# Delta-net inverse levels: the level mask moves from GpSimd copies of the lower block to VectorE's move of the first product

## The chip, the cores and the metric

The kernel runs on one core of one Trainium2 chip. The metric is the device time of one execution in microseconds (us); lower is better. The time of the kernel before is 3520.67 us, the median of three runs (3517.77, 3520.88, 3520.67).

## The reference, cut to what matters

The kernel is one inference step of a two-layer decoder trunk: layer 0 is a recurrent mixer (an RG-LRU and four gated DeltaNet heads), layer 1 a sparse attention, each followed by an MLP. The change lies in the DeltaNet part of layer 0. For each chunk of tokens and each head it needs the solution of a unit lower triangular system:

```python
kb = k * beta[..., None]
lmat = jnp.where(strict, jnp.einsum('bhnid,bhnjd->bhnij', kb, k) * decay, 0.0)
amat = lmat + jnp.eye(C, dtype=f32)
rhs = jnp.concatenate([v * beta[..., None], kb * jnp.exp(gc)[..., None]], axis=-1)
sol = lax.linalg.triangular_solve(amat, rhs, left_side=True, lower=True, unit_diagonal=True)
u, w = sol[..., :DV], sol[..., DV:]
...
def step(S, inp):
    vnew = u_i - w_i @ S
    o = qg_i @ S + a_i @ vnew
    S = S * gl_i + kd_i.T @ vnew
```

There are 1024 prompt tokens and 32 sample tokens. The kernel takes the prompt in eight pieces of 128 tokens and the 32 sample tokens as a ninth, small piece, and inverts the matrix of each piece explicitly.

## The kernel before, in words

All engines run hand-written streams, and each engine takes its instructions in the order in which they are written; semaphores are the only link between them. The DeltaNet stage has one tile of 128 x 4 x 128 numbers (four heads side by side) for each intermediate. `dn["lt"]` is the lower block transposed, `dn["lm"]` the lower block, `dn["xi"]` and `dn["xti"]` the inverse so far and its transpose, both double buffered.

The inverse is built by doubling the size of the solved diagonal blocks. Its start (blocks of 2) is made by VectorE: `first_xt` (L2115, L2116) from `lt`, and `first_x` (L2122, L2123) from `lm`. Then come six levels l = 0 to 5. Level l needs the part of the lower block that links neighbouring solved blocks:

- GpSimd has made `lo0` to `lo5`, six masked copies of `lm` (`level_parts`, L1234), two buffers of each.
- TensorE: `level_y(c, l)` (L1426) multiplies `lo{l}` with `xti` into PSUM bank 3.
- ScalarE: `y_copy(c, l)` (L1789) moves this first product from PSUM to `yy` in SBUF.
- TensorE: `level_x(c, l)` multiplies `xi` and `yy` into bank 5 (L1441) and, but for the last level, `yy` and `xi` into bank 4 (L1445).
- VectorE: `level_xt` (L2133) subtracts bank 5 from `xti`, and `level_xi` (L2142) bank 4 from `xi`.

A loop over c runs through the prompt pieces. Between the levels of piece c, the streams have other work written in: the preparation of piece c+1 and the state update of piece c-1. On TensorE these are `key_state`(c-1) (L1454) and `gates`(c+1) (L1366, L1368) between `level_y` and `level_x` of level 0, `betas` (L1376) and `new_values` (L1461) at level 1, `keys_t` and `outputs` at level 2, `values_t`, `key_key` (L1399) and `state_step` (L1476) at level 3, `lower` (L1415) at level 4, `key_query` (L1406) at level 5. On VectorE the order in one turn of the loop is

```python
right_side(c - 1)                      # L2147
level_xt(c, 0); level_xi(c, 0); decay(c + 1)                          # L2065
level_xt(c, 1); level_xi(c, 1); key_gate(c + 1)                       # L2076, L2078
level_xt(c, 2); level_xi(c, 2); decay_beta(c + 1); query_gate(c + 1)  # L2093, L2088
level_xt(c, 3); level_xi(c, 3); lower_t(c + 1); first_xt(c + 1)       # L2100, L2115, L2116
level_xt(c, 4); level_xi(c, 4); state(c - 1); first_x(c + 1)          # L2155, L2122, L2123
level_xt(c, 5); attention(c + 1)                                      # L2106
```

ScalarE makes the six `y_copy` moves of a piece between its exponentials and scaled copies; it also makes `lm` (`lower_copy`, L1784), once a piece.

Of the kernel before, what the change touches and what calls it, by code (L numbers as in the profile page):

```python
# [78 lines left out]
def dn_constants():  # L79

    c = np.zeros((C_N, P, P), np.float32)
    i = np.arange(P)
    row, col = i[:, None], i[None, :]
    c[C_IDENT] = row == col
    c[C_ONES] = 1.0
    c[C_UPPER] = np.where(row <= col, 0.0, MASKED)
    c[C_STRICT] = row < col

    def level(b):
        return (row // (2 * b) == col // (2 * b)) & (row // b % 2 == 1) & (col // b % 2 == 0)  # L90

    c[C_NEG1] = -1.0 * level(1)
    c[C_NEG1T] = -1.0 * level(1).T
    for l in range(LEVELS):
        c[C_LEVEL + l] = level(2 << l)
    for h in range(DN_H):
        c[C_SELB + h, h, :] = 1.0
        c[C_SELG + h, 32 + h, :] = 1.0
    same = row // DEC_SEQ == col // DEC_SEQ
    c[C_UPPER_S] = np.where(same & (row <= col), 0.0, MASKED)  # L100
    c[C_STRICT_S] = same & (row < col)
    c[C_STRIP, :, 64] = 1.0
    c[C_COLS, :, 0:DEC_BATCH] = row // DEC_SEQ == np.arange(DEC_BATCH)[None, :]
    return np.ascontiguousarray(c.transpose(1, 0, 2))
# [81 lines left out]
def build(nc, A, O):  # L186

    ctx = ExitStack()
    with ctx:
# [69 lines left out]
        TAIL = M0 + 16 * ROW  # L259
        names = ["egb", "dec", "decb", "lt", "lm", "yy", "rr", "vn"]  # L260
        names += [n for n in ("attn", "vb", "qg", "kbg") for _ in range(2)] + ["xi", "st", "xi"]
        names += [n for n in ["xti"] + [f"lo{l}" for l in range(LEVELS)] for _ in range(2)]
        dn = {}
        for k, n in enumerate(names):
            dn.setdefault(n, []).append(at(f"dn_{n}_{k}", [P, DN_H, P], F32, G0 + HB * k))
# [22 lines left out]
        def quad(bank):  # L288
            return ps[:, bank, :].rearrange("p (h n) -> p h n", h=4)
# [17 lines left out]
        def out_dma(eng, dst, src):  # L307
# [6 lines left out]
            "x_spilled x_back0 x_back1 uc0 conv_done tail_mm tail_sb gate_w ri_mm ri_read rg_exp rg_m2 rg_sqrt rg_gelu ht_mm ht_sb "  # L314
            "cn_sq cn_mm cn_sqrt cn_out rg_done rows_a rows_exp rows_b wax_zero "
            "pe_col pe_bc pe_bcb pe_qk decb_r xt0_r gl_r pe_kk pe_kt pe_vt pe_l pe_y pe_x pe_ks pe_vn pe_o pe_ds "
            "cn_rec cn_bc pe_xi xi_sb egb_r cols_r dec_r dec_e kd_r vb_r lm_r y_sb vn_r o_st kbg_r qg_r attn_r lt_r x0_r x_sb rr_r st_r lo_r "
            "state_out s0_in kdm_r s0_out silu_z mix_h mix_l seam y_r y_mm y_act y_dve hu_r hsq_r hh_r hl_r").split()}
        SHARED_N = {("mlp", 0): 1, ("mlp", 1): 3}

# [858 lines left out]
        @block.gpsimd  # L1179
        def _(pool):  # L1180
            own = Chain(pool, pool_chain)
            pool.memset(eps_col, EPS).then_inc(w_split, 1)
            pool.memset(one_col, 1.0).then_inc(w_split, 1)

            own.then(pool.memset(ident[:, :], 0.0))
            own.then(pool.affine_select(out=ident[:, :], in_=ident[:, :], compare_op=ALU.not_equal, fill=1.0, base=0,
                                        pattern=[[-1, P]], channel_multiplier=1))
            own.did(pool.memset(ones[:, :], 1.0))
            pool.drain().then_inc(const_in, 1)

            def split(kts, extra=0):
                def body(j, off):
                    pool.wait_ge(w_loaded[j % 2], 16 * (j // 2 + 1 + extra) + off * 8)
                    pool.wait_ge(mm_out, j + off + 1)
                    n = kts * P
                    pool.tensor_tensor(w_hi[:, j % 2, 0:n], w_raw[:, j % 2, 0:n], ones[:, 0:1].to_broadcast([P, n]),  # L1196
                                       ALU.mult).then_inc(w_hi_done, 1)
                    pool.wait_ge(w_hi_done, j + off + 1)
                    pool.tensor_tensor(w_lo[:, j % 2, 0:n], w_raw[:, j % 2, 0:n], w_hi[:, j % 2, 0:n].bitcast(F32),  # L1199
                                       ALU.subtract).then_inc(w_split, 1)  # L1200
                return body


            extra = {0: 0, 1: 0}

            def split_units(first, count, per, kts):
                units(pool, first, count, per,
                      lambda j, off: split(kts, extra[j % 2])(j, off))

            def mlp_split(l):  # L1210
                first = FIRST[f"mlp{l}"]
                with pool.Fori(0, FF_CHUNKS) as c:
                    for q in range(12):
                        split(KT if q < FT else FT, extra[(first + q) % 2])(first + q, c * 12)

            end_phase(pool, "pool")
            split_units(FIRST["rec_in"], 24, 2, KT)
            extra[0] += 1
            split_units(FIRST["rec_in"] + 24, 1, 1, KT)

            pool.wait_ge(mm_out, 2 + U_REC_IN)
            pool.memset(wax[:, :, :, :], 0.0).then_inc(S["wax_zero"], 1)
            end_phase(pool, "pool")
            end_phase(pool, "pool")
            own.then(pool.memset(rows[:, :], 0.0))
            own.then(pool.memset(dn["st"][:, :, :], 0.0))
            end_phase(pool, "pool")
            end_phase(pool, "pool")

            def level_parts(c):  # L1230
                w, levels = (P, LEVELS) if c < QB else (SMP, 1)
                pool.wait_ge(S["lm_r"], c + 1)
                for l in range(levels):
                    pool.tensor_tensor(dn[f"lo{l}"][c % 2][0:w, :, 0:w], dn["lm"][0:w, :, 0:w],  # L1234
                                       cst[0:w, C_LEVEL + l:C_LEVEL + l + 1, 0:w].to_broadcast([w, DN_H, w]),
                                       ALU.mult).then_inc(S["lo_r"], 1)

            for c in range(QB + 1):
                level_parts(c)
            end_phase(pool, "pool")  # L1240
            split_units(FIRST["rec_out"], U_REC_OUT, 2, KT)
            mlp_split(0)
            rest_of_pool(pool, split_units, mlp_split)
# [3 lines left out]
        def _(pe):  # L1247
# [169 lines left out]

            def level_y(c, l):
                _, w = span_of(c)
                pe.wait_ge(S["lo_r"], c * LEVELS + l + 1)  # L1420
                if l:
                    pe.wait_ge(S["x_sb"], c * LEVELS + l)
                else:
                    pe.wait_ge(S["xt0_r"], c + 1)
                for h in range(DN_H):
                    mm = pe.matmul(quad(3)[0:w, h, 0:w], dn[f"lo{l}"][c % 2][0:w, h, 0:w], dn["xti"][c % 2][0:w, h, 0:w],  # L1426
                                   start=True, stop=True)
                mm.then_inc(S["pe_y"], 1)

# [162 lines left out]
        def _(act):  # L1592
# [186 lines left out]
            def lower_copy(c):  # L1779
                w = width_of(c)  # L1780
                act.wait_ge(S["pe_l"], c + 1)
                if c:
                    act.wait_ge(S["lo_r"], c * LEVELS)
                act.activation(dn["lm"][0:w, :, 0:w], quad(2)[0:w, :, 0:w], ACT.Copy).then_inc(S["lm_r"], 1)  # L1784

            def y_copy(c, l):
                w = width_of(c)
                act.wait_ge(S["pe_y"], c * LEVELS + l + 1)
                act.activation(dn["yy"][0:w, :, 0:w], quad(3)[0:w, :, 0:w], ACT.Copy).then_inc(S["y_sb"], 1)  # L1789

            def value_copy(c):
                act.wait_ge(S["pe_vn"], c + 1)
# [10 lines left out]
            value_beta(0)  # L1803
            lower_copy(0)
            for c in range(QB):
                y_copy(c, 0)
                columns(c + 1)
                gate_exp(c + 1)
                y_copy(c, 1)
                decay_exp(c + 1)  # L1810
                if c:
                    value_copy(c - 1)
                y_copy(c, 2)
                key_decay(c + 1)
                y_copy(c, 3)
                if c:
                    output_copy(c - 1)
                value_beta(c + 1)
                y_copy(c, 4)
                lower_copy(c + 1)  # L1820
                y_copy(c, 5)
            w = SMP
            y_copy(QB, 0)
            value_copy(QB - 1)
            output_copy(QB - 1)
            act.wait_ge(S["pe_ks"], QB + 1)
# [57 lines left out]
        def _(dve):  # L1884
# [233 lines left out]
            def first_x(c):  # L2118
                w = width_of(c)
                xi = dn["xi"][c % 2][0:w, :, 0:w]  # L2120
                dve.wait_ge(S["lm_r"], c + 1)
                own.then(dve.tensor_tensor(xi, dn["lm"][0:w, :, 0:w], mask(C_NEG1, w), ALU.mult))  # L2122
                dve.tensor_tensor(xi, xi, mask(C_IDENT, w), ALU.add).then_inc(S["x0_r"], 1)  # L2123

            def level_xt(c, l):
                w = width_of(c)
                xti = dn["xti"][c % 2][0:w, :, 0:w]
                dve.wait_ge(S["pe_x"], c * LEVELS + l + 1)
                if l:
                    dve.wait_ge(S["x_sb"], c * LEVELS + l)  # L2130
                else:
                    dve.wait_ge(S["xt0_r"], c + 1)
                dve.tensor_tensor(xti, xti, quad(5)[0:w, :, 0:w], ALU.subtract).then_inc(S["x_sb"], 1)  # L2133
# [185 lines left out]
```

## Time and profile before

| | |
|---|---|
| median of three runs | 3520.67 us |
| profiled execution | 3520.2 us |
| its span in the trace | 3518.4 us |
| TensorE matmul busy | 3022.9 us (86%) |
| VectorE busy | 1344.2 us (38%) |
| ScalarE busy | 742.6 us (21%) |
| GpSimd busy | 922.1 us (26%) |

In the trace, PE is TensorE's matmul row, PEld its weight loads, DVE is VectorE, ACT ScalarE, POOL GpSimd. Start times count from the start of the span. The DeltaNet loop over the eight prompt pieces lies between about 491 and 700 us. PEclk is the granted clock of TensorE as a share of its full speed (1.00 is 2.4 GHz, 0.50 is 1.2 GHz).

### The profile page before, as it was taken

The numbers are of one execution on the slowest core, as the hardware profiler recorded it, in microseconds if no ns is written. First come the engines' busy times: TensorE is split into PE (matmuls) and PEld (weight loads), VectorE is DVE, ScalarE is ACT, GpSimd is POOL, SyncE is SP. The second block draws the span as 40 slices with busy tenths as digits, with TensorE's granted clock in tenths as the row PEclk, the third lists the DMA queues.
The fourth block names the chain that finished last, engine by engine and source line by source line (L and its number), as shares of the span: only waits on it lengthen the run. The fifth ranks groups of instructions, "written<-read, shape, count | busy, mean of one in ns | idle before, by whom it ended". The sixth has DMA issues, their size and how long they took to land.

```text
span 3518.4 us, 44240 instructions
## 1 busy us (share of the span) xinstructions
PE 3022.9 (86%) x17455; PEld 2746.5 (78%) x17464; DVE 1344.2 (38%) x1829; ACT 742.6 (21%) x1144; POOL 922.1 (26%) x561
## 2 busy tenths in 40 slices
PE   6999389969899999999998900689889999999996
PEld 5999169949899999999994300344579999999996
DVE  6641556643422222225111588753124322222225
ACT  3320523320200000002001465233211100000001
POOL 2433012213233434343330100000003333333331
PEclk8999679959999999999996755699769999999998
DMA  4110000011111111112211110000321111111111
GB/s 137 42 48 21 33 25 1 2 58 63 31 45 45 48 45 45 48 45 73 66 40 46 30 36 0 1 24 10 106 72 42 37 43 41 44 45 45 45 45 64
DMA packets 237206, 152.71 MB, mean 43 GB/s; under 512 B 21243, under 2 KB 232884, under 8 KB 236169
## 3 DMA queue, kind: packets, MB, share of 16 engines
q1 hardware_dynamic: 226000, 121.17, 12.1%
q10 hardware_dynamic: 11116, 30.33, 2.4%
q8 instruction: 57, 0.93, 0.1%
q14 instruction: 33, 0.27, 0.0%
HBM read 133.46 MB, written 18.01 MB: 43 GB/s over the span
## 4 chain that ended last, share of the span: by engine, by line
PE 71%; DVE 10%; ACT 4%; issue 2%; ACTq 0%; DVEq 0%; DMA 0%
PE ps L1301 52%; ACT junk L822 2%; PE ps L651 2%; PE ps L720 2%; PE ps L684 1%; PE ps L1441 1%; DVE sc L951 1%; PE ps L1426 1%; PE ps L1350 1%; PE ps L1445 1%; DVE hl L2273 1%; PE ps L753 1%; PE ps L622 1%; PE ps L608 1%; PE ps L1341 1%
## 5 line engine op out<-in xcount | busy, mean ns | idle before, releaser
L1196 POOL TENSOR_TENSOR w_hi<-w_raw,ones 128x512 fp32r<-128x512 f32 (+1 forms) x250 | 370.5, 1482 | 2226.6 <-PE ps L1301 1975.5
L1301 PE MATMUL ps<-xh,w_hi 128*128 128x352 f32 x2928 | 638.8, 326 | 59.1 <-DVE xl L2224 20.7
L1301 PE MATMUL ps<-xh,w_lo 128*128 128x352 f32 x2928 | 634.6, 324 | 0.0
L1301 PE MATMUL ps<-xl,w_hi 128*128 128x352 f32 x2928 | 634.6, 325 | 0.0
L1301 PEld LDWEIGHTS ps<-xh,w_hi 128*128 128x128 f32 x2928 | 502.7, 190 | 63.7 <-issue 59.9
L1301 PEld LDWEIGHTS ps<-xh,w_lo 128*128 128x128 f32 x2928 | 506.3, 189 | 0.0
L1301 PEld LDWEIGHTS ps<-xl,w_hi 128*128 128x128 f32 x2928 | 501.2, 189 | 0.0
L1199 POOL TENSOR_TENSOR w_lo<-w_raw,w_hi 128x512 fp32r<-128x512 f32 (+1 forms) x250 | 481.0, 1924 | 19.6
L2289 DVE TENSOR_TENSOR x<-x,ps 128x1056 f32<-128x1056 f32 x128 | 160.5, 1254 | 501.7 <-PE ps L1301 501.7
L1301 PE MATMUL ps<-hh,w_hi 128*128 128x352 f32 x1536 | 333.0, 325 | 13.7 <-DVE hl L2273 13.7
L1865 ACT ACTIVATE hs<-hu 128x1056 f32<-128x1056 f32 x64 | 69.7, 1089 | 1253.3 <-DVE hu L2265 1253.3
L1301 PE MATMUL ps<-hh,w_lo 128*128 128x352 f32 x1536 | 331.1, 323 | 0.0
L1301 PE MATMUL ps<-hl,w_hi 128*128 128x352 f32 x1536 | 330.4, 323 | 0.0
L2265 DVE SCALAR_TENSOR_TENSOR hu<-ps,rstd 128x1056 f32<-128x1056 f32 x64 | 80.5, 1258 | 560.6 <-PE ps L1301 560.1
L651 PE MATMUL ps<-oq 128*128 128x512 f32 (+3 forms) x192 | 92.8, 578 | 216.8 <-DVEq L335 180.1
L1301 PEld LDWEIGHTS ps<-hh,w_hi 128*128 128x128 f32 x1536 | 260.8, 189 | 17.9 <-ACT hh L1867 17.9
L1301 PEld LDWEIGHTS ps<-hh,w_lo 128*128 128x128 f32 x1536 | 263.3, 188 | 0.0
L1301 PEld LDWEIGHTS ps<-hl,w_hi 128*128 128x128 f32 x1536 | 261.0, 188 | 0.0
L651 PEld LDWEIGHTS ps<-oq 128*128 128x128 f32 x192 | 39.6, 227 | 253.7 <-DVEq L335 180.9
L1234 POOL TENSOR_TENSOR dn_lo<-dn_lm,cst 128x512 f32<-128x512 f32 (+1 forms) x49 | 67.4, 1409 | 206.2 <-ACT dn_lm L1784 206.2
L2273 DVE TENSOR_TENSOR hl<-hs,hh 128x1056 fp32r<-128x1056 f32 x64 | 115.1, 1809 | 7.2 <-DVE hu L2265 5.2
L977 DVE TENSOR_SCALAR_CACHE_REDUCE junk<-sc,trial 128x384 f32<-128x384 f32 (+4 forms) x130 | 98.7, 815 | 1.1
(364 smaller groups left out, 3025.2 us busy)
## 6 DMA issues: line engine op xcount, KB each, us to landing
w_raw<-in_w_up SPq DMA_DIRECT2D x64, 512.0 KB, 4.0
w_raw<-in_w_down SPq DMA_DIRECT2D x128, 256.0 KB, 2.7
w_raw<-in_w_in_rec SPq DMA_DIRECT2D x24, 512.0 KB, 3.9
x_spill<-x ACTq DMA_DIRECT2D x2, 4224.0 KB, 12.3
x<-x_spill ACTq DMA_DIRECT2D x4, 2112.0 KB, 7.7
w_raw<-in_w_in_att SPq DMA_DIRECT2D x16, 512.0 KB, 3.7
kpg<-in_cache_k SPq DMA_DIRECT2D x64, 128.0 KB, 2.0
vpg<-in_cache_v SPq DMA_DIRECT2D x64, 128.0 KB, 2.0
```

Source lines behind the costliest of these rows:

```text
L651: pe.matmul(ps[:, bank, 0:cn], oq[:, GRP * kv + g, i * P:(i + 1) * P], oq[:, 8 + kv, c0:c0 + cn], start=True, stop=False, skip_group_check ...
L720: pe.matmul(out, vpg[b % 4][:, p, kv * P:(kv + 1) * P], pt_s[:, p, 32 * q4:32 * q4 + 16], start=p == 0, stop=False)
L822: ins = act.activation(junk[0:pn, junk_off[q]:junk_off[q] + w], s, ACT.Sign, scale=-1.0, bias=trial[0:pn, q:q + 1].bitcast(F32), accum_out ...
L977: own.did(dve.tensor_scalar(junk[0:pn, junk_off[q]:junk_off[q] + w], s, lim, 0.0, op, ALU.add, accum_out=cnt[0:pn, q:q + 1]))
L1196: pool.tensor_tensor(w_hi[:, j % 2, 0:n], w_raw[:, j % 2, 0:n], ones[:, 0:1].to_broadcast([P, n]), ALU.mult).then_inc(w_hi_done, 1)
L1199: pool.tensor_tensor(w_lo[:, j % 2, 0:n], w_raw[:, j % 2, 0:n], w_hi[:, j % 2, 0:n].bitcast(F32), ALU.subtract).then_inc(w_split, 1)
L1234: pool.tensor_tensor(dn[f"lo{l}"][c % 2][0:w, :, 0:w], dn["lm"][0:w, :, 0:w], cst[0:w, C_LEVEL + l:C_LEVEL + l + 1, 0:w].to_broadcast([w, ...
L1301: mm = pe.matmul(ps[:, 3 * (j % 2) + t, 0:n], w[:, j % 2, k * P:(k + 1) * P], r[:, k, c0:c0 + n], start=(k == 0 and p == 0), stop=(k == kt ...
L1865: act.activation(hs[:, q % 2, :], hu[:, q % 2, :], ACT.Square).then_inc(S["hsq_r"], 1)
L2265: dve.scalar_tensor_tensor(hu[:, q % 2, :].rearrange("p (a t) -> p a t", a=3), set_view(first + q, 0, 3)[:, :, 0:352], 0.0, r3, ALU.max, A ...
L2273: dve.tensor_tensor(hl[:, q - 1, :], hs[:, (q - 1) % 2, :], hh[:, q - 1, :].bitcast(F32), ALU.subtract)\
L2289: dve.tensor_tensor(xm, xm, set_view(j, 0, 3)[:, :, 0:352], ALU.add).then_inc(set_free, 1)
```

## The change

The six masked copies are gone, and GpSimd does nothing in this stage any more. `level_y` multiplies the whole lower block with `xti`, and the mask is put on the product: VectorE moves the product from PSUM bank 3 to `yy` with one multiplication by the (transposed) level mask, at the head of `level_xt`. ScalarE's `y_copy` is gone. `lm` becomes a double buffer, and ScalarE waits, before it writes it, for the products of the piece two back instead of for GpSimd.

```diff
     for l in range(LEVELS):
-        c[C_LEVEL + l] = level(2 << l)
+        c[C_LEVEL + l] = level(2 << l).T
...
-        names += [n for n in ["xti"] + [f"lo{l}" for l in range(LEVELS)] for _ in range(2)]
+        names += ["xti", "xti", "lm"]
...
-            def level_parts(c):
-                w, levels = (P, LEVELS) if c < QB else (SMP, 1)
-                pool.wait_ge(S["lm_r"], c + 1)
-                for l in range(levels):
-                    pool.tensor_tensor(dn[f"lo{l}"][c % 2][0:w, :, 0:w], dn["lm"][0:w, :, 0:w],
-                                       cst[0:w, C_LEVEL + l:C_LEVEL + l + 1, 0:w].to_broadcast([w, DN_H, w]),
-                                       ALU.mult).then_inc(S["lo_r"], 1)
-
-            for c in range(QB + 1):
-                level_parts(c)
...
             def level_y(c, l):
                 _, w = span_of(c)
-                pe.wait_ge(S["lo_r"], c * LEVELS + l + 1)
                 if l:
                     pe.wait_ge(S["x_sb"], c * LEVELS + l)
                 else:
                     pe.wait_ge(S["xt0_r"], c + 1)
+                    pe.wait_ge(S["lm_r"], c + 1)
                 for h in range(DN_H):
-                    mm = pe.matmul(quad(3)[0:w, h, 0:w], dn[f"lo{l}"][c % 2][0:w, h, 0:w], dn["xti"][c % 2][0:w, h, 0:w],
+                    mm = pe.matmul(quad(3)[0:w, h, 0:w], dn["lm"][c % 2][0:w, h, 0:w], dn["xti"][c % 2][0:w, h, 0:w],
                                    start=True, stop=True)
                 mm.then_inc(S["pe_y"], 1)
...
             def lower_copy(c):
                 w = width_of(c)
                 act.wait_ge(S["pe_l"], c + 1)
-                if c:
-                    act.wait_ge(S["lo_r"], c * LEVELS)
-                act.activation(dn["lm"][0:w, :, 0:w], quad(2)[0:w, :, 0:w], ACT.Copy).then_inc(S["lm_r"], 1)
-
-            def y_copy(c, l):
-                w = width_of(c)
-                act.wait_ge(S["pe_y"], c * LEVELS + l + 1)
-                act.activation(dn["yy"][0:w, :, 0:w], quad(3)[0:w, :, 0:w], ACT.Copy).then_inc(S["y_sb"], 1)
+                if c >= 2:
+                    act.wait_ge(S["pe_y"], (c - 1) * LEVELS)
+                act.activation(dn["lm"][c % 2][0:w, :, 0:w], quad(2)[0:w, :, 0:w], ACT.Copy).then_inc(S["lm_r"], 1)
...
-                y_copy(c, 0)
...
-                y_copy(c, 5)
...
-                own.then(dve.tensor_tensor(xi, dn["lm"][0:w, :, 0:w], mask(C_NEG1, w), ALU.mult))
+                own.then(dve.tensor_tensor(xi, dn["lm"][c % 2][0:w, :, 0:w], mask(C_NEG1, w), ALU.mult))
                 dve.tensor_tensor(xi, xi, mask(C_IDENT, w), ALU.add).then_inc(S["x0_r"], 1)
+
+            def level_yy(c, l):
+                w = width_of(c)
+                dve.wait_ge(S["pe_y"], c * LEVELS + l + 1)
+                dve.tensor_tensor(dn["yy"][0:w, :, 0:w], quad(3)[0:w, :, 0:w], mask(C_LEVEL + l, w), ALU.mult).then_inc(S["y_sb"], 1)
 
             def level_xt(c, l):
                 w = width_of(c)
                 xti = dn["xti"][c % 2][0:w, :, 0:w]
+                level_yy(c, l)
                 dve.wait_ge(S["pe_x"], c * LEVELS + l + 1)
```

## Rows read from the trace of the kernel before

**Rows 1.** Busy time by stretch: the whole loop, then one turn of it.

```profile
core 0: us, PE busy (x) PEld busy (x) DVE busy (x) ACT busy (x) POOL busy (x), PEclk, DMA share, GB/s
491.00:700.53 209.53, 205.41 (x1745) 196.91 (x1745) 141.58 (x238) 69.82 (x166) 66.06 (x49) 1.00 0.01 1
570.00:596.50 26.50, 26.13 (x223) 25.23 (x223) 18.35 (x31) 9.03 (x21) 8.38 (x7) 1.00 0.00 1
```

**Rows 2.** Who waited for whom, 480 to 700 us (total, times, longest).

```profile
POOL dn_lo L1234 <- ACT dn_lm L1784: 206.2, 9, 68.6
...
DVE dn_xti L2133 <- PE ps L1441: 56.9, 35, 3.0
```

**Rows 3.** Timeline, levels 1 and 2 of the turn: start, duration, engine, line.

```profile
571.94 1.13 PE L1426 MATMUL ps<-dn_xti,dn_lo 128*128 128x128 f32 x8
...
572.60 1.12 DVE L2065 SCALAR_TENSOR_TENSOR dn_dec<-ps,cols,cst 128x128 f32<-128x128 f32 x4
...
574.58 0.97 PEld L1441 LDWEIGHTS ps<-dn_yy,dn_xi 128*128 128x128 f32 x8
...
578.00 0.69 DVE L2078 TENSOR_TENSOR dn_kbg<-dn_kbg,dn_egb 128x512 f32<-128x512 f32 x1
...
579.70 0.97 PEld L1441 LDWEIGHTS ps<-dn_yy,dn_xi 128*128 128x128 f32 x8
```

**Rows 4.** Timeline, levels 4 and 5 and level 0 of the next piece.

```profile
587.52 0.68 DVE L2100 TENSOR_TENSOR dn_lt<-ps,dn_decb 128x512 f32<-128x512 f32 x1
588.02 0.60 ACT L1789 ACTIVATE dn_yy<-ps 128x512 f32<-128x512 f32 x1 [3.00 <-PE ps L1426]
588.31 0.69 DVE L2115 TENSOR_TENSOR dn_xti<-dn_lt,cst 128x512 f32<-128x512 f32 x1
...
588.71 0.97 PEld L1441 LDWEIGHTS ps<-dn_yy,dn_xi 128*128 128x128 f32 x8
...
589.04 0.69 DVE L2116 TENSOR_TENSOR dn_xti<-dn_xti,cst 128x512 f32<-128x512 f32 x1
...
590.80 0.69 DVE L2142 TENSOR_TENSOR dn_xi<-dn_xi,ps 128x512 f32<-128x512 f32 x1 [0.21 <-PE ps L1445]
591.41 1.12 DVE L2155 SCALAR_TENSOR_TENSOR dn_st<-dn_st,g_last,ps 128x128 f32<-128x128 f32 x4
...
592.44 1.52 DVE L2122 TENSOR_TENSOR dn_xi<-dn_lm,cst 128x512 f32<-128x512 f32 x1
592.56 0.97 PEld L1441 LDWEIGHTS ps<-dn_yy,dn_xi 128*128 128x128 f32 x8
...
594.00 1.64 DVE L2123 TENSOR_TENSOR dn_xi<-dn_xi,cst 128x512 f32<-128x512 f32 x1
...
594.45 1.06 PE L1454 MATMUL ps<-dn_st,dn_kbg 128*128 128x128 f32 x8
...
596.16 0.68 DVE L2106 TENSOR_TENSOR dn_attn<-ps,dn_dec 128x512 f32<-128x512 f32 x1
596.35 0.74 PEld L1441 LDWEIGHTS ps<-dn_yy,dn_xi 128*128 128x128 f32 x6
...
596.76 0.67 DVE L2147 TENSOR_TENSOR dn_rr<-dn_vb,ps 128x512 f32<-128x512 f32 x1
```

**Rows 5.** Timeline, the start of the loop (piece 0, level 0).

```profile
490.12 1.75 DVE L2122 TENSOR_TENSOR dn_xi<-dn_lm,cst 128x512 f32<-128x512 f32 x1
...
493.67 0.97 PEld L1441 LDWEIGHTS ps<-dn_yy,dn_xi 128*128 128x128 f32 x8 [0.32 <-issue]
```

**Rows 6.** Busy time and granted clock: the stage's start, then a stretch of layer 1.

```profile
488.00:492.00 4.00, 2.14 (x17) 1.98 (x18) 3.90 (x6) 0.60 (x2) 2.30 (x2) 1.00 0.43 118
...
2464.40:2484.88 20.48, 15.87 (x79) 7.89 (x80) 2.80 (x7) 6.67 (x15) 0.00 (x0) 0.83 0.41 117
```

**Rows 7.** The costliest groups of the page: GpSimd's masked copies.

```profile
L1234 POOL TENSOR_TENSOR dn_lo<-dn_lm,cst 128x512 f32<-128x512 f32 (+1 forms) x49 | 67.4, 1409 | 206.2 <-ACT dn_lm L1784 206.2
```

More of the change, by code:

```diff
@@ L316, in build @@
             "pe_col pe_bc pe_bcb pe_qk decb_r xt0_r gl_r pe_kk pe_kt pe_vt pe_l pe_y pe_x pe_ks pe_vn pe_o pe_ds "
-            "cn_rec cn_bc pe_xi xi_sb egb_r cols_r dec_r dec_e kd_r vb_r lm_r y_sb vn_r o_st kbg_r qg_r attn_r lt_r x0_r x_sb rr_r st_r lo_r "
+            "cn_rec cn_bc pe_xi xi_sb egb_r cols_r dec_r dec_e kd_r vb_r lm_r y_sb vn_r o_st kbg_r qg_r attn_r lt_r x0_r x_sb rr_r st_r "
             "state_out s0_in kdm_r s0_out silu_z mix_h mix_l seam y_r y_mm y_act y_dve hu_r hsq_r hh_r hl_r").split()}
@@ L1805, in _ @@
             for c in range(QB):
-                y_copy(c, 0)
                 columns(c + 1)
                 gate_exp(c + 1)
-                y_copy(c, 1)
                 decay_exp(c + 1)
@@ L1812, in _ @@
                     value_copy(c - 1)
-                y_copy(c, 2)
                 key_decay(c + 1)
-                y_copy(c, 3)
                 if c:
@@ L1818, in _ @@
                 value_beta(c + 1)
-                y_copy(c, 4)
                 lower_copy(c + 1)
-                y_copy(c, 5)
             w = SMP
-            y_copy(QB, 0)
             value_copy(QB - 1)
```

## The prediction

> **What bounds the kernel now.** I first split the span by stretch, to see which engine has no slack where the change lies. In the loop over the eight prompt pieces TensorE is busy 205.41 of 209.53 us, in one turn of 26.50 us it is busy 26.13, at full clock [rows 1]. So TensorE sets the time of this stage, and a turn takes about 26.5 us. VectorE is busy 18.35 us of the turn, ScalarE 9.03, GpSimd 8.38. Two limits follow. At most 209.5 - 205.4 = 4.1 us can be won inside the loop by taking waits away from TensorE. And whatever makes TensorE wait is added to the kernel's time in full, eight times over.
>
> The waits say who is late for whom. GpSimd sat 206.2 us waiting for its next lower block, in 9 waits [rows 2]: it is not on the path, and its removal frees nobody by itself. VectorE's 56.9 us of waiting before its update of the transposed inverse were waits for TensorE [rows 2]. That idle time looks like room for the new work, but it lies after the second product of each level, and the new work is needed before that product. Whether it fits has to be read from the order in time, level by level [rows 3, 4].
>
> **The change part by part.**
>
> GpSimd's copies: 49 instructions of 1409 ns go [rows 7], off the path. What they cost is on VectorE: during them `first_x` took 1.52 + 1.64 us, while the same kind of operation on the same shape took 0.69 us when GpSimd was idle [rows 4]. That gives VectorE back 0.83 + 0.95 = 1.8 us a turn. The Trainium skill, "GPSIMD Engine Reference", sections "Engine selection" and "Key points", goes the same way: it gives elementwise work to VectorE, which does it about twice as fast, and warns that GpSimd contends with VectorE instructions of two SBUF inputs. By that rule alone the move is a gain; the second rival below prices it.
>
> ScalarE's six moves of 0.60 us go (it has 17 us of slack a turn), and its other products come no later. The new waits of `lower_copy` and `level_y(c, 0)` are on work done long before: `lm` is written during level 4 of the turn before.
>
> VectorE's six masked moves are the matter. Their price is not shown directly. The nearest rows are an operation of the same shape on one PSUM and one SBUF operand, 0.67 to 0.68 us, and one with the broadcast mask, 0.69 [rows 4]. I take 0.69. The bounds are ScalarE's plain copy, 0.60, and four separate 128-column pieces, 1.12. Together 6 x 0.69 = 4.1 us a turn, against 1.8 us given back: VectorE goes from 18.35 to about 20.7 us, still less than a turn. So the question is only the queue: VectorE takes its work in order, and the masked move stands behind what was written between two levels, where ScalarE was free to move the product at once. Back to back, VectorE starts a 512-column operation 0.60 us after the one before (596.16 to 596.76), 0.73 when it waits for the result (588.31 to 589.04), and 1.03 us after the four `state` pieces (591.41 to 592.44) [rows 4]. TensorE starts to load about 0.10 us after the end of what it waited for.
>
> - Level 1: `decay` starts at 572.60, the masked move can start 1.03 later, at 573.63 (the product is there at 571.94 + 1.13 = 573.07), ends at 574.32, and TensorE could load at 574.42. It loaded at 574.58 [rows 3], since it had `betas` and `new_values` to do. Hidden, by 0.16.
> - Level 2: behind `key_gate`, 578.00 + 0.60 + 0.69 + 0.10 = 579.39, against 579.70 [rows 3]. Hidden, by 0.31. Level 3 has the same number of operations ahead and more TensorE work beside it.
> - Level 4: ahead stand `lower_t` and the two of `first_xt`. The last starts at 589.04, so the move starts at 589.64, ends at 590.33, and TensorE loads at 590.43 instead of 588.71 [rows 4]. TensorE has only the small `lower` to do meanwhile. **+1.72 us.**
> - Level 5: ahead stand `state` and `first_x`. From 591.41: `first_x` at 592.44, now uncontended, so its second part at 593.17, the move at 593.77, its end at 594.46, the load at 594.56 instead of 592.56 [rows 4]. TensorE has only `key_query`, which was finished by then. **+2.00 us.**
> - Level 0 of the next piece: `right_side` waits for `key_state`, whose end was 594.45 + 1.06 = 595.51, 2.95 us after the last load of level 5 (592.56) [rows 4]; that distance stays. So `right_side` starts at +2.99, the move at +3.59, it ends at +4.28, TensorE loads at +4.38. Before it loaded at 596.35 - 592.56 = +3.79 [rows 4]. **+0.59 us.**
>
> The three are in series on TensorE, so a turn grows by 1.72 + 2.00 + 0.59 = 4.31 us. After each of these the other streams are shifted as a whole, and nothing else is late. In the first turn TensorE has no work of an earlier piece to cover levels 1 to 3, and in the last the side work belongs to the small sample piece and is short; I take both as ordinary turns, uncertain by 3 us together. Eight turns: 8 x 4.31 = 34.5 us.
>
> The start gains a little. The first load of level 0 stood at 493.67 behind the contended `first_x` that began at 490.12 [rows 5]. Uncontended it is 490.12 + 0.73 + 0.60 to `attention`, + 0.60 to the masked move, + 0.69 + 0.10 = 492.84: 0.8 us less. `level_y(0, 0)` also waits no more for a masked copy, which only has to come before that.
>
> Sum: 34.5 - 0.8 = 33.7 us. The profiled execution took 3520.2 us, its span 3518.4; it becomes 3553.9, and the median of the runs, which lies 0.5 us above it, 3554. The bounds: with 0.60 for the masked move, three on the path a turn, it is 8 x 3 x 0.09 = 2 us less. With 1.12 it is 8 x 3 x 0.43 = 10 us more, and levels 1 and 2 lose their cover (0.27 + 0.12, another 3 us). If VectorE starts each operation only at the end of the one before (0.08 to 0.09 more for about five a turn), it is 3 to 4 us more. So the forecast's own range is 3547 to 3570, the first and last turns included.
>
> **The rivals.**
>
> *The clock falls in the new waits.* TensorE would be busy about 26.1 of 30.8 us, 85%, with waits of some 2 us twice a turn. For a fall: in a stretch of layer 1 TensorE was busy 15.87 of 20.48 us, 77%, and the granted clock averaged 0.83, a third of the time at 1.2 GHz [rows 6]. Against it: at the stage's start it was busy only 2.14 of 4.00 us, and the clock stayed at 1.00, that is 2.4 GHz [rows 6]. If a third of each turn ran at half clock, about 10 us of it would do 5 us of work: 8 x 5 = 40 us on top, 3594. The Trainium skill, "TensorE: Matmul & The Clock Gate", section "A second HAM failure mode: psum-queue depth-cycling", speaks for this rival: it tells of frequent short idle times between groups of matmuls that let the clock swing between its levels. Rows 6 bear it out for layer 1 and not for this stage.
>
> *Not slower: VectorE keeps up.* The place is levels 4 and 5, the mechanism the contention that goes. If what stands ahead of the masked move were finished by the time the product is, the move would cost TensorE only 0.69 in place of 0.60 at two levels, 8 x 0.18 = 1.4 us, less the 0.8 of the start: 3521. This decides once VectorE's work ahead of the move at level 5 ends within about 1 us of the start of `level_xi` at 590.80; by then the move has to start, to be done for a load at 592.56 [rows 4]. Counted above, it starts at 593.77 even with all 1.8 us of relief, so the relief would have to be twice what the rows show.
>
> *Faster.* If all the relief, 1.8 us in 8 turns, or 14 us, were on the path, the time would be 3506. TensorE's idle time excludes that: 4.1 us in the loop and 0.8 at the start give 3516 at best, and this is not even 0.2% below. It takes something outside the trace's account.
>
> **How the numbers follow.** About 0.2%, 7 us, can be told from no change. The queue as counted: 0.80. The clock on top of it: 0.10. VectorE keeps up, or nearly: 0.07. Faster by more than 0.2%: 0.03. Slower is then 0.80 + 0.10 = 0.90, the same 0.07, faster 0.03. The likeliest is the queue, 3554. The range is its own, opened to 3545 and 3575 for a milder form of either neighbour; it leaves out most of the clock's case and the other two, about 0.2.
>
> **What would show it.** GpSimd has nothing between 490 and 700 us. `first_x` takes 0.69 us twice. The masked move takes 0.67 to 0.69 us, six times a turn. A turn is 30.8 us, with TensorE's new waits named as waits for `yy` from VectorE: before the load of L1441 at level 4 (about 1.5 us), at level 5 (2.0) and at level 0 (0.7), and none at levels 1 to 3 in the middle turns. The granted clock stays at 1.00 through the loop. The prediction is wrong if the masked move is dearer than 0.8 us, if a turn shows waits elsewhere, or if the clock row of the loop is below 1.00.

## The result and the profile after

The kernel after takes 3551.34 us (median of four runs, 3548.56 to 3551.63), the kernel before 3520.78 (four runs, 3517.77 to 3521.45). The ratio is 1.0087, with a 95% interval of 1.0069 to 1.0104: slower by 30.6 us. Forecast were 3554 us and 33.7 us more.

The profiled execution took 3551.29 us, its span is 3549.4. In `level_x`, L1430 is now what L1441 was before, L1434 what L1445 was; `level_y` is L1415, the masked move L2105.

Busy time of each engine by stretch, in the kernel after: up to TensorE's first load of L1430, the loop up to the load of level 0 of the small ninth piece, the rest, and one turn (the columns are those of [rows 1]).

```profile
0.00:492.69 492.69, 385.34 (x2125) 349.11 (x2125) 232.81 (x231) 150.79 (x219) 121.68 (x62) 0.88 0.19 55
492.69:731.41 238.72, 205.72 (x1727) 195.41 (x1727) 156.52 (x284) 42.79 (x114) 0.00 (x0) 1.00 0.00 1
731.41:3549.40 2817.99, 2432.78 (x13612) 2201.70 (x13612) 971.31 (x1363) 523.14 (x762) 732.78 (x450) 0.89 0.15 45
...
600.86:631.34 30.48, 26.39 (x223) 25.22 (x221) 20.30 (x37) 5.79 (x15) 0.00 (x0) 1.00 0.01 1
```

Before, the same cuts lie at 493.67 and 700.53 of 3518.4. So the start is 1.0 us shorter, the loop 238.72 - 206.86 = 31.9 us longer, and the rest differs by 0.1 us: all of the loss is in the loop. TensorE makes the same products there in a longer time. Against [rows 1], a turn is 30.48 us, VectorE is busy 20.30 us in it instead of 18.35, ScalarE 5.79 instead of 9.03, GpSimd nothing, and the clock stays at 2.4 GHz.

Who waited for whom, 480 to 740 us, in the kernel after (total, times, longest).

```profile
DVE dn_xti L2116 <- PE ps L1430: 68.3, 49, 2.3
PEld ps L1430 <- DVE dn_yy L2105: 36.4, 28, 2.0
```

The second line is the new one against the kernel before: TensorE's weight loads of the second product now wait 36.4 us for VectorE's masked move, 28 times. VectorE itself still idles 68.3 us for TensorE. Each waits for the other in turn, and neither is busy all the time.

The timeline of levels 4 and 5 and the next level 0, the kernel after. It answers to [rows 4].

```profile
600.36 0.69 DVE L2092 TENSOR_TENSOR dn_xti<-dn_lt,cst 128x512 f32<-128x512 f32 x1
...
601.09 0.69 DVE L2093 TENSOR_TENSOR dn_xti<-dn_xti,cst 128x512 f32<-128x512 f32 x1
601.70 0.68 DVE L2105 TENSOR_TENSOR dn_yy<-ps,cst 128x512 f32<-128x512 f32 x1
602.43 0.97 PEld L1430 LDWEIGHTS ps<-dn_yy,dn_xi 128*128 128x128 f32 x8 [1.64 <-DVE dn_yy L2105]
...
605.13 1.12 DVE L2138 SCALAR_TENSOR_TENSOR dn_st<-dn_st,g_last,ps 128x128 f32<-128x128 f32 x4
...
606.16 0.69 DVE L2099 TENSOR_TENSOR dn_xi<-dn_lm,cst 128x512 f32<-128x512 f32 x1
606.88 0.69 DVE L2100 TENSOR_TENSOR dn_xi<-dn_xi,cst 128x512 f32<-128x512 f32 x1
607.49 0.69 DVE L2105 TENSOR_TENSOR dn_yy<-ps,cst 128x512 f32<-128x512 f32 x1
608.23 0.97 PEld L1430 LDWEIGHTS ps<-dn_yy,dn_xi 128*128 128x128 f32 x8 [2.00 <-DVE dn_yy L2105]
...
610.12 1.06 PE L1443 MATMUL ps<-dn_st,dn_kbg 128*128 128x128 f32 x8
...
611.28 0.69 DVE L2130 TENSOR_TENSOR dn_rr<-dn_vb,ps 128x512 f32<-128x512 f32 x1 [0.57 <-PE ps L1443]
611.89 0.68 DVE L2105 TENSOR_TENSOR dn_yy<-ps,cst 128x512 f32<-128x512 f32 x1
612.63 0.97 PEld L1430 LDWEIGHTS ps<-dn_yy,dn_xi 128*128 128x128 f32 x8 [0.64 <-DVE dn_yy L2105]
```

The three waits are in brackets: 1.64 us behind `first_xt`, 2.00 behind `state` and `first_x`, 0.64 behind `right_side`, which itself waited 0.57 us for `key_state`. Uncontended, `first_x` takes 0.69 us twice, where [rows 4] showed 1.52 and 1.64. The masked move costs 0.68 to 0.69.

From the distances between TensorE's loads of the second product, a middle turn by its steps (us; "0-1" is from the load of level 0 to that of level 1; "5-0" ends at the next piece):

| kernel | 0-1 | 1-2 | 2-3 | 3-4 | 4-5 | 5-0 | turn |
|---|---|---|---|---|---|---|---|
| before | 4.68 | 5.12 | 5.12 | 3.88 | 3.85 | 3.80 | 26.45 |
| after | 4.61 | 5.06 | 5.05 | 5.56 | 5.80 | 4.40 | 30.48 |
| difference | -0.07 | -0.06 | -0.07 | +1.68 | +1.95 | +0.60 | +4.03 |

The six middle turns give 6 x 4.03 = 24.2 us, the first turn 28.51 - 23.33 = 5.2, the last 27.36 - 24.83 = 2.5: together 31.9, the growth of the loop.

### The profile page after: what moved, and what is told of

Its sections match the earlier page's. It is cut to its first block, busy times and chain, and to the rows that moved or that the text cites. A ratio compares the mean times of both kernels' runs of the same rounds, so it can differ in the third digit from the quotient of the medians.

```text
span 3549.4 us, 44158 instructions
## 1 busy us (share of the span) xinstructions
PE 3023.8 (85%) x17464; PEld 2746.2 (77%) x17464; DVE 1360.6 (38%) x1878; ACT 716.7 (20%) x1095; POOL 854.5 (24%) x512
## 4 chain that ended last, share of the span: by engine, by line
PE 70%; DVE 11%; ACT 4%; issue 2%; DVEq 0%; ACTq 0%; DMA 0%
PE ps L1290 52%; ACT junk L822 2%; PE ps L651 2%; PE ps L720 2%; PE ps L684 1%; PE ps L1430 1%; DVE sc L951 1%; PE ps L1339 1%; PE ps L1434 1%; DVE hl L2256 1%; PE ps L753 1%; PE ps L622 1%; PE ps L1415 1%; PE ps L608 1%; PE ps L1330 1%
## 5 line engine op out<-in xcount | busy, mean ns | idle before, releaser
L1926 DVE SCALAR_TENSOR_TENSOR uc<-ub,prm,uc 128x1080 f32<-128x1080 f32 x48 | 81.3, 1693 | 46.6 <-ACT uc L1636 42.0
```

Of the source, the lines that this page charges most:

```text
L1926: ins = dve.scalar_tensor_tensor(uc[:, 0:UB - 3], ub[:, i:i + UB - 3], prm[:, ds(R_CONV + i * CT + u, 1)], uc[:, 0:UB - 3], ALU.mult, ALU.add)
```

## Experiments

Three theories stood against each other. *Queue*: the loss comes from the place of the masked move in VectorE's order. *Load*: it is the work added to VectorE, wherever it stands. *Mask*: it is the multiplication by the mask, or the product with the whole lower block. Step lengths below are of middle turns at full clock, read as in the table above.

### The move alone, without mask, with GpSimd's copies

The edit of the kernel before, shortened: ScalarE's `y_copy` and its calls go, and `level_xt` begins with `level_yy(c, l)` on VectorE.

```diff
-            def y_copy(c, l):
...
-                y_copy(c, 0)
...
+            def level_yy(c, l):
+                w = width_of(c)
+                dve.wait_ge(S["pe_y"], c * LEVELS + l + 1)
+                dve.tensor_copy(dn["yy"][0:w, :, 0:w], quad(3)[0:w, :, 0:w]).then_inc(S["y_sb"], 1)
```

> The kernel before with one part of the change alone: VectorE instead of ScalarE moves the first product (a plain copy, at the same place in VectorE's order as the masked move of the change); GpSimd's masked copies stay. Theory 'queue' (the loss is the place of the move in VectorE's order): all three waits of TensorE appear (level 4 by 1.7, level 5 by 2.0, level 0 by 0.6 us a turn), and level 5 is 1.8 us longer still, because first_x stays contended: a turn of about 32.5 us, the time about 3520.7 + 8 x 6.1 + 1 = 3570 us. Rival 'mask' (the loss is the multiplication by a mask, or the product with the whole lower block): nothing of it is here, 3521 us. Rival 'load' (VectorE's extra 4 us a turn, wherever it stands): about 3551, as with the change.

It took 3568.94 us, a ratio of 1.0136 (1.0119 to 1.0153). Steps 4.67, 5.12, 5.12, 5.56, 7.13, 4.40, a turn of 32.0. The three waits are there without any mask, and the copy costs VectorE the same 0.68 us as the masked move. So neither the mask nor the product with the whole lower block is the cause. The rest of the loss, step 4-5 at 7.13 instead of 5.80, is in VectorE's rows of its timeline at level 5:

```profile
616.57 1.08 DVE L2110 TENSOR_TENSOR dn_xi<-dn_lm,cst 128x512 f32<-128x512 f32 x1
617.68 1.64 DVE L2111 TENSOR_TENSOR dn_xi<-dn_xi,cst 128x512 f32<-128x512 f32 x1
619.24 0.68 DVE L2116 COPY dn_yy<-ps 128x512 f32<-128x512 f32 x1
619.97 0.97 PEld L1441 LDWEIGHTS ps<-dn_yy,dn_xi 128*128 128x128 f32 x8 [3.27 <-DVE dn_yy L2116]
```

`first_x`, slowed by GpSimd (1.08 + 1.64 us instead of 0.69 twice), is ahead of the move, and TensorE waits 3.27 us.

That the time came so close to the 3570 forecast is in part luck. The clean turn was 0.5 us shorter than forecast, but in four of the six middle turns the granted clock fell for a while (0.95 over the turn instead of 1.00), and they took 33.3 to 33.6 us.

### GpSimd's copies back in the kernel after

The main part of the edit; the six tiles and their semaphore come back too, and ScalarE waits for GpSimd at two places.

```diff
+            for c in range(QB):
+                pool.wait_ge(S["lm_r"], c + 1)
+                if c:
+                    pool.wait_ge(S["lo_r"], c * LEVELS)
+                for l in range(LEVELS):
+                    pool.tensor_tensor(dn[f"lo{l}"][:, :, :], dn["lm"][c % 2][:, :, :],
+                                       cst[:, C_LEVEL + l:C_LEVEL + l + 1, :].to_broadcast([P, DN_H, P]),
+                                       ALU.mult).then_inc(S["lo_r"], 1)
...
                 if c >= 2:
                     act.wait_ge(S["pe_y"], (c - 1) * LEVELS)
+                    act.wait_ge(S["lo_r"], (c - 1) * LEVELS)
...
+            act.wait_ge(S["lo_r"], QB * LEVELS)
```

> The kernel after, with GpSimd again making its six masked copies a piece (nobody reads them; only the reuse of buffers waits for them). It undoes the relief alone. Theory: first_x lies within GpSimd's eight microseconds and takes 1.5 + 1.6 us instead of 0.69 + 0.69; it stands ahead of the masked move at level 5, so the wait there grows by 1.8 us: a turn of 32.3 instead of 30.5 us, the start 1 to 2 us later, the time about 3551.3 + 8 x 1.8 + 1.5 = 3567 us. Rival (the relief is hidden somewhere, GpSimd's removal was worth nothing): 3551 us.

It took 3575.93 us (1.0158, 1.0141 to 1.0175), 24.6 us above the kernel after. A clean turn is 31.82 us, with step 4-5 at 7.14: the relief is 1.34 us a turn, not 1.8. The first operation of `first_x` took 1.09 us here and 1.52 in [rows 4], the second 1.63 and 1.64. Both fall wholly within the time of GpSimd's copies. What differs is how much of the running copy is left. In this kernel:

```profile
585.19 1.28 POOL L1234 TENSOR_TENSOR dn_lo<-dn_lm,cst 128x512 f32<-128x512 f32 x1
...
585.92 1.09 DVE L2109 TENSOR_TENSOR dn_xi<-dn_lm,cst 128x512 f32<-128x512 f32 x1
```

In the kernel before, beside 592.44 + 1.52 of [rows 4], and in before_step4 (a variant of the last group below):

```profile
592.14 1.27 POOL L1234 TENSOR_TENSOR dn_lo<-dn_lm,cst 128x512 f32<-128x512 f32 x1
```

```profile
591.14 0.69 DVE L2122 TENSOR_TENSOR dn_xi<-dn_lm,cst 128x512 f32<-128x512 f32 x1
...
591.18 1.77 POOL L1234 TENSOR_TENSOR dn_lo<-dn_lm,cst 128x512 f32<-128x512 f32 x1
```

VectorE's operation ended 0.54 us after the end of the running copy in the first pair (587.01 after 586.47) and 0.55 after in the second (593.96 after 593.41). In the third it started before the copy and took its 0.69 us, and the copy took 1.77 instead of 1.27. So in these rows whichever of the two starts second is stretched until the first is over.

Eight turns give 8 x 1.34 = 11 us, and the first load of L1430 came at 495.63 instead of 492.69, 3 us later. The rest, about 11 us, goes with falls of the clock: the granted clock fell in five of the first seven turns, to a mean of 0.86 to 0.95 over the turn. The very first was among them (its step 0-1 took 6.10 us instead of 4.47). The single places below show such a fall in its rows. GpSimd's removal was thus worth 1.34 us a turn to the kernel after. In the kernel before it had been almost hidden: the slow `first_x` ended 0.4 us behind ScalarE's move at the start (493.55 against 493.17, load at 493.67 [rows 5]), and it cost 0.12 us a turn, since it delays the last update of xti, for which the load of the next level 0 waits (596.24, load at 596.35 [rows 4]). In before_step4, where the first operation took 0.69 us, that step is 3.68 us instead of 3.80.

### A second, satisfied wait

```diff
             def level_y(c, l):
+                pe.wait_ge(S["lm_r"], c + 1)
                 if l:
                     pe.wait_ge(S["x_sb"], c * LEVELS + l)
                 else:
                     pe.wait_ge(S["xt0_r"], c + 1)
-                    pe.wait_ge(S["lm_r"], c + 1)
```

> The kernel after, with one more wait at the head of each level_y of TensorE, on a semaphore that has long been reached. In the kernel before, level_y waited for GpSimd's copy and for xti, and TensorE loaded 0.11 us after xti was done; after the change it waits for xti alone at levels 1 to 5, and loads 0.05 us after. Theory 'second wait': the extra satisfied wait costs 0.06 us at each of five levels, so the levels 0-1, 1-2 and 2-3 go back from 4.61, 5.06, 5.05 to 4.67, 5.12, 5.12 us, a turn from 30.48 to about 30.8, the time plus 2.4 us, 3553.7. Rival (the 0.06 us came from something else, such as the operand or GpSimd's silence): a turn stays 30.48, the time 3551.3.

Steps went back to 4.68, 5.12, 5.12, with 5.56, 5.80, 4.40 unchanged: a clean turn of 30.67 us, 0.19 more. The 0.06 us a level is real, and at levels 4, 5 and 0 it is hidden, since TensorE waits for VectorE there. In the timelines, VectorE's update of xti ended at 598.77 in the kernel after and TensorE loaded at 598.82; with the second wait the same pair is 574.92 and 575.04 (update, then load, of each kernel):

```profile
598.08 0.69 DVE L2116 TENSOR_TENSOR dn_xti<-dn_xti,ps 128x512 f32<-128x512 f32 x1 [1.67 <-PE ps L1430]
598.82 0.97 PEld L1415 LDWEIGHTS ps<-dn_xti,dn_lm 128*128 128x128 f32 x8
```

```profile
574.23 0.69 DVE L2116 TENSOR_TENSOR dn_xti<-dn_xti,ps 128x512 f32<-128x512 f32 x1 [1.25 <-PE ps L1430]
...
575.04 0.97 PEld L1415 LDWEIGHTS ps<-dn_xti,dn_lm 128*128 128x128 f32 x8
```

The time was 3555.69 us (1.0098, 1.0081 to 1.0115), 4.3 above the kernel after instead of 2.4; two middle turns and the last one of the profiled execution had a fall of the clock, which added 1.0, 1.6 and 0.5 us.

### Fewer waits in the kernel before

```diff
-                pe.wait_ge(S["lo_r"], c * LEVELS + l + 1)
+                if c == QB or l in (0, 2):
+                    pe.wait_ge(S["lo_r"], c * LEVELS + (1 if c == QB else 2 if l == 0 else LEVELS))
```

> The kernel before, where level_y waits for GpSimd's copies only at level 0 (for two of them) and level 2 (for all six), instead of at each level. Theory 'second wait': levels 1, 3, 4 and 5 lose 0.06 us each, a turn goes from 26.45 to 26.2 us, the time to about 3520.7 - 2 = 3518.7 us. Rival: no difference in the turn, 3520.7.

A turn fell from 26.45 to 26.32 us (steps 4.61, 5.12, 5.05, 3.89, 3.79, 3.87): three of the four steps gained 0.06, and step 5-0 gave 0.07 back. The start was 1.3 us later, since two copies instead of one are waited for. The time, 3520.4 us (1.0000, 0.999 to 1.001), can't be told from that of the kernel before.

### The three places, one at a time

In each of these, only VectorE's order differs from the kernel after. The edits are shown shortened, one line for a level.

```diff
 # yy4_early
-  level_xi(c, 3); lower_t(c + 1); first_xt(c + 1); level_yy(c, 4); level_xt(c, 4)
+  level_xi(c, 3); lower_t(c + 1); level_yy(c, 4); first_xt(c + 1); level_xt(c, 4)
 # yy5_early
-  level_xi(c, 4); state(c - 1); first_x(c + 1); level_yy(c, 5); level_xt(c, 5)
+  level_xi(c, 4); level_yy(c, 5); state(c - 1); first_x(c + 1); level_xt(c, 5)
 # yy0_early
-  right_side(c - 1); level_yy(c, 0); level_xt(c, 0)
+  level_yy(c, 0); right_side(c - 1); level_xt(c, 0)
```

> The kernel after, with the masked move of level 4 one place earlier in VectorE's order: behind lower_t, ahead of the two operations of first_xt. Same instructions on every engine. Theory 'queue': TensorE's load of level 4 comes 1.5 us sooner (level 3 to 4 from 5.56 to about 4.05 us, as lower_t still stands ahead), the other levels stay, a turn is 28.95 instead of 30.48 us, the time 3551.3 - 12 = 3539 us. Rival 'load' (VectorE's added 4 us a turn are the loss, wherever they stand): 3551 us.

> The kernel after, with the masked move of level 5 ahead of state and first_x. Theory 'queue': level 4 to 5 goes from 5.80 to 3.9 us, but state and first_x, 2.4 us, are now ahead of the last update of xti, attention and right_side, so level 5 to the next level 0 grows from 4.40 to about 4.75: a turn of 28.9 us, the time 3551.3 - 8 x 1.55 = 3539 us. Rival 'load': 3551 us.

> The kernel after, with the masked move of level 0 ahead of right_side, which waits for key_state. Theory 'queue': TensorE's wait there goes, level 5 to 0 falls from 4.40 to 3.79 us, TensorE's own work; a turn of 29.87 us, the time 3551.3 - 4.9 = 3546.5 us. Rival 'load': 3551 us.

| kernel | 3-4 | 4-5 | 5-0 | turn | expected turn | time | ratio, interval |
|---|---|---|---|---|---|---|---|
| yy4_early | 4.04 | 5.79 | 4.40 | 28.95 | 28.95 | 3534.35 | 1.0050, 1.0034 to 1.0065 |
| yy5_early | 5.57 | 3.88 | 4.75 | 28.92 | 28.9 | 3543.66 | 1.0074, 1.0058 to 1.0089 |
| yy0_early | 5.56 | 5.79 | 3.68 | 29.76 | 29.87 | 3542.53 | 1.0068, 1.0053 to 1.0083 |

Each shortens its own step, and every step is within about 0.1 us of what was expected. VectorE's work is the same in all, so *load* falls. The three times follow the turns less well. yy4_early is 4.7 us below the 3539 that its turns give. Its loop is 11.0 us shorter than that of the kernel after (227.70 against 238.72), and what lies behind the loop, which the edit does not touch, is another 6.2 us shorter. For yy5_early, 28.92 us a turn would give 3539; three of its turns took 30.40. For yy0_early the runs spread from 3538.50 to 3547.99, and three turns of the profiled one, the slowest of the four, took 31.2 to 31.4. A clean and a longer turn of yy0_early, busy time by stretch:

```profile
550.36:580.12 29.76, 26.13 (x224) 25.15 (x222) 20.25 (x37) 5.79 (x15) 0.00 (x0) 1.00 0.01 1
580.12:611.27 31.15, 27.61 (x224) 26.71 (x223) 20.26 (x37) 5.79 (x15) 0.00 (x0) 0.95 0.00 1
```

Its timeline in the longer turn, at level 4:

```profile
600.42 1.43 PEld L1430 LDWEIGHTS ps<-dn_yy,dn_xi 128*128 128x128 f32 x8 [1.64 <-DVE dn_yy L2105]
...
601.73 1.83 PEld L1434 LDWEIGHTS ps<-dn_xi,dn_yy 128*128 128x128 f32 x8
```

Eight loads took 0.97 us at 2.4 GHz and take 1.83 here. The granted clock was 0.50, that is 1.2 GHz, from 601 to 604 us, shortly after the wait for the masked move, and 1.00 again from 606 us on. The turn took 1.4 us longer.

### VectorE's order written around the moves

Shortened, one line for a level; the lines with a plus differ from the kernel after in their order.

```diff
+  level_yy(c, 0); attention(c); right_side(c - 1); level_xt(c, 0); level_xi(c, 0); decay(c + 1)
   level_yy(c, 1); level_xt(c, 1); level_xi(c, 1); key_gate(c + 1)
   level_yy(c, 2); level_xt(c, 2); level_xi(c, 2); decay_beta(c + 1)
+  level_yy(c, 3); lower_t(c + 1); query_gate(c + 1); level_xt(c, 3); level_xi(c, 3)
+  level_yy(c, 4); first_xt(c + 1); level_xt(c, 4); level_xi(c, 4)
+  level_yy(c, 5); state(c - 1); level_xt(c, 5); first_x(c + 1)
```

> The kernel after, with VectorE's order written around the masked moves: each stands where its product is ready, and the side work (lower_t and query_gate at level 3, first_xt at 4, state at 5, attention and right_side at 0) stands between the masked move and the update of xti, while TensorE makes the second product; first_x stands behind the last update. The same instructions on every engine. Theory 'queue': no wait of TensorE longer than the chain product, move, product, update (3.88 us a level) is left; levels 4.61, 5.05, 5.05, 3.88, 3.95, 3.87, a turn of 26.4 us, and with the start 1 us sooner the time is 3519 us, as before the change. Rival 'load': 3551 us. If the clock falls in some turns, each adds 1 to 1.6 us.

It took 3519.16 us (1.0007, 0.9998 to 1.0016). Steps 4.61, 5.05, 5.05, 3.89, 3.88, 3.86, a turn of 26.35 us:

```profile
570.74:597.09 26.35, 26.00 (x222) 25.20 (x221) 20.28 (x37) 5.79 (x15) 0.00 (x0) 1.00 0.00 1
```

VectorE is busy 20.28 us as in the kernel after, with the same instructions, and the loss of 30 us is gone: the interval of the ratio holds 1. The clock stayed at 2.4 GHz through the loop. By the trace the loop is still 1.4 us longer than before the change, because of its first turn, 25.31 us against 23.33.

### More work for TensorE where it waits

```diff
                 key_key(c + 1)
-                if c:
-                    state_step(c - 1)
                 level_x(c, 3)
                 level_y(c, 4)
                 lower(c + 1)
+                if c:
+                    state_step(c - 1)
```

all_early_step4 is all_early with this edit, before_step4 the kernel before with it, step4_again a second measurement of all_early_step4. The kernel before took 3518.14 us beside all_early, 3519.86 beside all_early_step4 and before_step4, 3519.58 beside the last two. moves_first is all_early_step4 with `level_yy` of levels 1, 2 and 3 ahead of `decay`, `key_gate` and `decay_beta`, and `query_gate` ahead of `lower_t`.

> all_early, and TensorE's state_step stands at level 4 behind lower instead of at level 3. TensorE has 1.8 to 2.2 us of side work between the products of levels 1 to 3 but 0.4 at level 4, where it waits out the chain of 3.88 us. Moving 0.89 us there should shorten level 2 to 3 by 0.89 us and lengthen level 3 to 4 by 0.3: a turn 0.57 us shorter, 25.85 us, the time about 4 us under all_early, 3515 us, 0.15% under the kernel before. If the masked moves' queue still sets the turn instead of TensorE: no difference from all_early.

> The kernel before, with the same move of state_step to level 4 alone, to see whether a gain of the last kernel needs the change. Here lower waits for lower_t, 1.5 us after the load of level 4, so that state_step ends only 0.95 us after the old load of the second product: level 2 to 3 is 0.89 us shorter, level 3 to 4 is 0.95 longer, the time stays 3521 us. If lower's wait does not matter, 3516 us.

> all_early_step4, with the masked moves of levels 1, 2 and 3 also ahead of decay, key_gate and decay_beta, and query_gate ahead of lower_t. In the first turn TensorE has no work of an earlier piece, and levels 0-1 and 1-2 took 4.47 and 4.75 us there, with decay and key_gate ahead of the move, against 3.88 for the bare chain: they should fall to about 3.9 and 4.0, the first turn from 25.3 to about 23.9 us. At level 3 lower_t waits for key_key and holds up the update of xti; with query_gate ahead of it the update comes 0.14 us sooner: a turn 25.9 instead of 26.05 us. Together 2.4 us under all_early_step4, about 3512 us. If VectorE's order at levels 1 to 3 does not matter even in the first turn: 3514 us.

> all_early_step4 once more, beside moves_first on the same chip, for their difference: 3514 us, with the loop from the first load of L1430 to the 49th 205.8 us long. Its gain over the kernel before was larger by the runs (5.6 us) than by what its trace shows of the loop and the start (2 us): if the gain is that of the trace, the ratio comes out near 0.9994 here; if it is real, near 0.998 again.

| kernel | turn | first turn | loop | time | ratio to before, interval |
|---|---|---|---|---|---|
| before | 26.45 | 23.33 | 206.86 | | |
| all_early | 26.35 | 25.31 | 208.23 | 3519.16 | 1.0007, 0.9998 to 1.0016 |
| all_early_step4 | 26.05 | 25.32 | 205.84 | 3514.21 | 0.9983, 0.9974 to 0.9992 |
| step4_again | 26.05 | 25.33 | 205.84 | 3513.21 | 0.9983, 0.9974 to 0.9992 |
| moves_first | 25.92 | 23.73 | 203.48 | 3513.65 | 0.9985, 0.9976 to 0.9994 |
| before_step4 | 26.33 | 23.33 | 205.61 | 3516.31 | 0.9992, 0.9983 to 1.0001 |

The times of all_early_step4 are 0.17% below the kernel before in both measurements, and neither interval holds 1. The turn gained 0.30 us over all_early, not 0.57: step 2-3 fell by 0.89 (5.05 to 4.16), but step 3-4 rose by 0.58 (3.89 to 4.47), because the update of xti stands behind `lower_t`, which waits for `key_key`, and the second product of level 3 now comes 0.89 us sooner after `key_key` (timeline of all_early_step4):

```profile
582.71 0.69 DVE L2077 TENSOR_TENSOR dn_lt<-ps,dn_decb 128x512 f32<-128x512 f32 x1 [0.49 <-PE ps L1388]
...
583.32 0.68 DVE L2065 TENSOR_TENSOR dn_qg<-qkvz,dn_egb 128x512 f32<-128x512 f32 x1
583.92 0.68 DVE L2115 TENSOR_TENSOR dn_xti<-dn_xti,ps 128x512 f32<-128x512 f32 x1
...
584.66 0.97 PEld L1415 LDWEIGHTS ps<-dn_xti,dn_lm 128*128 128x128 f32 x8 [0.39 <-DVE dn_xti L2115]
```

moves_first shortened the loop by the 2.4 us that were expected (first turn 23.73, turn 25.92), yet its time is that of all_early_step4. And the gain of all_early_step4 over the kernel before, 5.7 and 6.4 us in its two measurements, is more than its trace shows in the loop and at the start: the loop is 1.0 us shorter, the first load 2.5 us sooner, of which the change explains 1. What lies behind the loop took 2817.9 us in the profiled execution of before and 2812.2 to 2818.4 in these. So differences of a few us outside the loop stand beside those inside it, and which part of them belongs to these kernels stays open. For before_step4 the interval reaches 1.0001; its steps 2-3 and 3-4 moved by -0.90 and +0.90, as expected. Yet its loop, 205.61 us, is as short as that of all_early_step4, 205.84: the middle turns are 0.28 us longer, but the first turn is 2.0 us shorter. So by the traces the gain inside the loop does not need the change; only moves_first has a shorter loop, by 2.1 us, and its time doesn't show it.

## Why the prediction was right

**What bounds.** Right. TensorE sets the stage, the loop took up every wait in full, and the work behind it took the same time to 0.1 us.

**GpSimd's copies.** Right in kind: off the path, `first_x` back to 0.69 us twice. The relief was already taken off in the sum, so that it shows only when it is undone: 1.34 us a turn with GpSimd's copies back, against 1.8 counted from [rows 4]. The term was read from one place where much of a running copy was left; 0.95 us for the second operation held, 0.83 for the first was 0.40 in that variant. The rule of the Trainium skill that elementwise work is better on VectorE ("GPSIMD Engine Reference", "Engine selection") holds for the operation itself, 0.68 us against GpSimd's 1409 ns in [rows 7], and decides nothing here: GpSimd's time was off the path and VectorE's order was on it.

**The price of the masked move.** 0.69 us taken, 0.68 to 0.69 measured. The far bound of 1.12 did not apply.

**Levels 1 to 3.** Right, hidden. What I missed is that they got shorter, by 0.06 to 0.07 us each: `level_y` lost its second wait. The prediction named the wait's removal only for `level_y(0, 0)` and priced it at nothing elsewhere. The runs price it at 0.06 us a level where TensorE is otherwise ready.

**Level 4, level 5, level 0.** Forecast +1.72, +2.00, +0.59; measured +1.68, +1.95, +0.60. The sum let TensorE load 0.10 us after the end of the masked move, and in the rows it loads 0.05 after: these are the 0.04 and 0.05 too much at levels 4 and 5. At level 0 the same 0.05 was made up by `right_side`, which started 0.10 us after `key_state` and not 0.04, so that the match to 0.01 us there is luck. Each was taken away alone by one place in VectorE's order. At level 0 the step fell by 0.72, to 3.68, below the 3.80 of the kernel before: there, by [rows 4], the last update of xti had stood behind the slow `first_x`, and that is over too. The prediction took the old load of level 0 for TensorE's own pace and did not see these 0.12 us.

**The sum.** Forecast 8 x 4.31 - 0.8 = 33.7 us, in the trace 31.9 - 1.0 + 0.1 = 31.0. The term that was too large is the turn, 4.03 instead of 4.31: 6 x 0.28 = 1.7 us, of which the second wait at levels 1 to 3 is 6 x 0.20 = 1.2. The first and last turn together came to 7.7 us against the 8.6 assumed, inside the 3 us left open, but partly by luck: the first, at 5.2, was above the ordinary 4.31 and the last, at 2.5, well below it, and the two errors offset each other. The range was not added up quite right either: the terms that the prediction lists reach from 3549 to 3574, not from 3547 to 3570. The result lies inside both. The start gained 1.0 where 0.8 was forecast.

**The rivals.** *VectorE keeps up* did not happen, but all_early shows that it was a matter of order alone: with the same work, VectorE does keep up. *Faster* was bounded by TensorE's idle time. *The clock falls* did not happen in the kernel after as profiled, at 1.00 through the loop, but it is no empty rival: in move_only, gpsimd_back, extra_wait, yy5_early and yy0_early the clock did fall in the loop, and a turn with a fall took 1.0 to 1.6 us more in most cases, and up to 3.8 in gpsimd_back, not the 5 us in every turn that I had priced from layer 1. The Trainium skill ("TensorE: Matmul & The Clock Gate", "A second HAM failure mode: psum-queue depth-cycling") tells, for another kernel, of short idle times between groups of matmuls with which the clock swings between its two levels. The traces of these variants agree with it (0.86 to 0.95 over a turn with a fall, 1.00 in others of the same loop); that of the kernel after does not show it. What decides whether a turn has a fall stays open.

## What to carry to other kernels

Moving an operation to an idle engine is priced by that engine's order, not by its busy share: VectorE idled a third of the time, and yet the moved operation cost 4 us a turn because at three places it stood behind work that could have come later, 2.4 us of it at the worst. Write down, for each place, when the input is ready, what stands ahead in the queue, and what the waiting engine has to do meanwhile; where the last is short, put the moved operation first and the side work behind it. The same change with the order rewritten can't be told in time from the kernel before.

## What was not expected of the hardware

A satisfied second wait in front of a group of matmuls was not free: TensorE's weight load came 0.05 us after the end of the operation that it waited for with one wait, and 0.11 to 0.12 us after with two (levels 1 to 3 at 4.61, 5.06, 5.05 and 4.68, 5.12, 5.12 us).

TensorE's granted clock fell to 1.2 GHz for a part of a turn, in a loop in which TensorE is busy 26 of 30 us, after a weight load had waited 1.64 us for VectorE. The same loop had such falls in some turns and not in others: in yy0_early, turns of 29.76 us at 1.00 and of 31.15 us at 0.95 stand side by side, with the same order of work.

VectorE's operation on two SBUF tiles and GpSimd's copy did not share the time: the one that started second was stretched until the first was over (1.09 and 1.52 us instead of 0.69 on VectorE, 1.77 instead of 1.27 on GpSimd).

A plain copy and a masked multiplication of 128 x 512 fp32 numbers out of PSUM cost VectorE the same, 0.68 us.
